# Seven block products in place of eight for the gate and up products of ten FFN column pairs

**Trace summary.** The page is one execution under the profiler, slowest core; times in us unless marked ns, Lnnn a source line. Parts: engine busy times, 40 slices in busy tenths (PEclk is TensorE's granted clock), DMA queues, the critical chain, the costliest instruction groups (busy, mean ns, idle before and its releaser), DMA issues. The chain is left out here.

```text
span 1408.8 us, 17324 instructions; the slowest of 8 cores (1391.1 to 1408.8 us)
## 1 busy us (share of the span) xinstructions
PE 1297.3 (92%) x6790; PEld 1099.4 (78%) x6790; DVE 712.0 (51%) x1075; ACT 481.0 (34%) x843; POOL 239.0 (17%) x244
## 2 busy tenths in 40 slices
PE   2899999999999999999998878899997898978997
PEld 2688777778888888888886667688987786878997
DVE  6534343434252524344477773644443574467874
ACT  3521111111111121202155553434243443466773
POOL 3510110101101011101005362000003341120100
PEclk9999999999999999999999897989999685588999
DMA  6211133333311514111122432211126554455882
GB/s 194 65 46 48 51 75 62 71 64 66 72 49 45 119 45 121 45 46 59 61 90 61 135 60 84 69 63 53 33 89 173 168 167 149 139 184 181 288 262 78
DMA packets 45388, 138.40 MB, mean 98 GB/s; under 512 B 10075, under 2 KB 13837, under 8 KB 44211
## 3 DMA queue, kind: packets, MB, share of 16 engines
q1 hardware_dynamic: 31280, 110.12, 24.5%
q0 software_dynamic: 9184, 20.06, 7.5%
q10 hardware_dynamic: 4844, 7.12, 2.0%
HBM read 130.17 MB, written 9.75 MB: 99 GB/s over the span
## 5 line engine op out<-in xcount | busy, mean ns | idle before, releaser
L639 PE MATMUL ps<-h,w_hi 128*128 128x512 f32 (+3 forms) x864 | 343.0, 397 | 26.7 <-DVE h L717 24.6
L640 PE MATMUL ps<-h,w_hi 128*128 128x512 f32 (+3 forms) x864 | 340.1, 394 | 0.0
L641 PE MATMUL ps<-h,w_lo 128*128 128x512 f32 (+3 forms) x864 | 338.0, 391 | 0.0
L604 DVE TENSOR_TENSOR w_lo<-w_raw,w_hi 128x1024 fp32r<-128x1024 f32 (+1 forms) x209 | 264.1, 1269 | 118.5 <-ACT w_hi L598 116.9
L598 ACT ACTIVATE w_hi<-w_raw 128x1024 fp32r<-128x1024 f32 (+1 forms) x209 | 215.7, 1041 | 189.2 <-PE ps L641 150.4
L639 PEld LDWEIGHTS ps<-h,w_hi 128*128 128x128 f32 x864 | 164.9, 191 | 66.0 <-issue 26.9
L641 PEld LDWEIGHTS ps<-h,w_lo 128*128 128x128 f32 x864 | 164.8, 191 | 36.0
L640 PEld LDWEIGHTS ps<-h,w_hi 128*128 128x128 f32 x864 | 164.9, 191 | 35.0
L639 PE MATMUL ps<-u_hi,w_hi 128*128 128x512 f32 x352 | 139.7, 397 | 4.5 <-issue 3.1
L1512 POOL TENSOR_TENSOR gate_f<-gate_f,rinv_columns 128x512 f32<-128x512 f32 x44 | 57.0, 1295 | 485.7 <-ACT gate_f L1623 485.7
L640 PE MATMUL ps<-u_lo,w_hi 128*128 128x512 f32 x352 | 138.7, 394 | 0.0
(11 more groups left out here) (325 smaller groups left out, 2005.8 us busy)
## 6 DMA issues: line engine op xcount, KB each, us to landing
w_raw<-w_chunks SPq DMA_DIRECT2D x201, 512.0 KB, 4.4
x_quarter<-x_t POOLq DMA_DIRECT2D x4, 1024.0 KB, 9.1
x_quarter<-x_t ACTq DMA_DIRECT2D x3, 1024.0 KB, 14.9
bias_rows<-bias_row POOLq DMA_DIRECT2D x3, 1024.0 KB, 46.1
w_raw<-w_chunks SPq DMA_DIRECT2D x8, 384.0 KB, 4.4
bias<-bias_rows POOLq DMA_DIRECT2D x8, 256.0 KB
cache_rows<-cache_b ACTq DMA_DIRECT2D x4, 384.0 KB, 4.0
bias<-bias_rows POOLq DMA_DIRECT2D x8, 160.0 KB
```

What stands on the lines that cost most here:

```text
L604: dve.tensor_tensor(lo_of[at][:, 0:w], raw_of[raw][:, 0:w], hi_of[at][:, 0:w].bitcast(F32), ALU.subtract).then_inc(w_lo_done, 1)
L639: pe.matmul(out, hi[:, n, :], r_hi, start=(n == 0), stop=False)
L640: pe.matmul(out, hi[:, n, :], r_lo, start=False, stop=False)
L641: last = pe.matmul(out, lo[:, n, :], r_hi, start=False, stop=(n == tiles - 1))
```

**Timings so far.**

- time, three runs (us): 1407.4, 1412.01, 1415.42; median 1412.01
- profiled execution, span of its slowest core: 1408.8 us (the eight cores: 1391.1 to 1408.8)
- the execution's own time: the span of its slowest core, 1408.8 us
- TensorE busy: 1297.3 us (92%)
- VectorE busy: 712.0 us (51%)
- ScalarE busy: 481.0 us (34%)
- GpSimd busy: 239.0 us (17%)
- stretch of the first FFN: about 24 to 760 us

**Task.**

```python
def rmsnorm(x, g):
    xf = x.astype(jnp.float32)
    y = xf * lax.rsqrt(jnp.mean(jnp.square(xf), axis=-1, keepdims=True) + EPS)
    return (y * g.astype(jnp.float32)).astype(x.dtype)

def half_ffn(x, pre_g, post_g, w_gate, w_up, w_down):
    h = rmsnorm(x, pre_g)
    u = jax.nn.silu(h @ w_gate) * (h @ w_up)
    return x + 0.5 * rmsnorm(u @ w_down, post_g)

def layer_prompt(x, p, rel_bias):
    x = half_ffn(x, p['ffn1_pre_g'], p['ffn1_post_g'], p['ffn1_w_gate'], p['ffn1_w_up'], p['ffn1_w_down'])
    h = rmsnorm(x, p['mix_pre_g'])
    qa, ka, va, logf, qb, kb, vb, ga, gb = in_projection(h, p['w_in'], p['b_f'])
    ...
```

**Patch.** Each of the last ten column pairs is treated as a 2x2 block product: two blocks of 128 FFN columns, two blocks of 512 features, two blocks of 512 tokens. It is formed from seven products of blocks (Winograd's form), each of 12 matmuls, where eight were formed before. Four of the seven weight factors are sums of blocks, formed by GpSimd; four of the seven activation factors are sums of blocks of `h`, formed and split once, after the first pair. The products are added partly in PSUM and partly by VectorE and ScalarE. For this `h` is normalized by VectorE after the first pair (8 operations for each quarter of the tokens), and gate and up no longer need the reciprocal root. The first pair takes one token half after the other. Weights are split in units of 128 x 512 for these products. The nine small products of the bias tables move from between the pairs to the end of the FFN, and the order of the work there changes.

```diff
     last = FFN_ITERS - 1
-    for i in range(last):
-        for f in (2 * i, 2 * i + 1):
-            for half in range(2):
-                s += [("gate1", f, half)] + ([("pre_sum", 2 * half), ("pre_sum", 2 * half + 1)] if f == 0 else [])
-                s += [("gate_scale", f, half), ("up1", f, half)]
-            if 4 <= f < 5 + len(BIAS_PIECES):
-                s += [("bias", f - 4)]
-        if i:
-            s += [("down1", i - 1, m, half) for m in range(KD) for half in range(2)]
-
-
+    for half in range(2):
+        s += [("gate1", 0, half), ("up1", 0, half), ("pre_sum", 2 * half), ("pre_sum", 2 * half + 1)]
+        s += [("gate_scale", 0, half), ("up_scale", 0, half)] + ([("norm", 0), ("norm", 1)] if half else [])
+        s += [("gate1", 1, half), ("up1", 1, half), ("gate_scale", 1, half), ("up_scale", 1, half)]
+    s += [("norm", 2), ("norm", 3), ("t_sum", 1), ("t_sum", 3), ("t_sum", 2), ("t_split", 1), ("b_split", 1)]
     down = lambda i, half: [("down1", i, m, half) for m in range(KD)]
-    wide = lambda half: [[(kind, f, half)] + ([("gate_scale", f, half)] if kind == "gate1" else [])
-                         for f in (2 * last, 2 * last + 1) for kind in ("gate1", "up1")]
-    s += sum(wide(0), []) + down(last - 1, 0) + down(last, 0)
-    g0, u0, g1, u1 = wide(1)
-    s += g0 + [("post_sum", 0)] + u0 + [("post_sum", 1), ("post_row", 0)] + g1 + [("post_row", 1), ("mix_high", 0)] + u1
+    both = lambda i: [("down1", i, m, half) for m in range(KD) for half in range(2)]
+    first = both(0)
+    s += first[:2] + [("t_sum", 4), ("t_split", 2), ("t_split", 3)] + first[2:] + [("t_split", 4), ("b_split", 2), ("b_split", 3)]
+
+    win = lambda kind, i: [("win", kind, i, r) for r in range(7)]
+    for i in range(1, FFN_ITERS):
+        s += win("gate", i) + (both(i - 1) if 1 < i < last else []) + win("up", i)
+
+    s += down(last - 1, 0) + down(last, 0)
     first, second = down(last - 1, 1), down(last, 1)
-    s += first[:4] + [("mix_high", 1), ("mix_square", 0)] + first[4:] + [("mix_square", 1)] + second[:2]
-    s += [("mix_sum", 0)] + second[2:4] + [("mix_sum", 1), ("mix_row", 0)] + second[4:] + [("mix_row", 1)]
+    s += first[:2] + [("post_sum", 0)] + first[2:4] + [("post_sum", 1), ("post_row", 0)] + first[4:6]
+    s += [("post_row", 1), ("mix_high", 0)] + first[6:] + second[:4]
+    s += [("mix_high", 1), ("mix_square", 0)] + second[4:] + [("mix_square", 1)]
+    s += [("bias", n) for n in range(len(BIAS_PIECES) + 1)]
+    s += [("mix_sum", 0), ("mix_sum", 1), ("mix_row", 0), ("mix_row", 1)]
     ka = lambda p: [("key", "a", p, 0, part) for part in range(2)]
     va = lambda n: [("value", "a", n, t) for t in range(KD)]
     s += [ka(0)[0], ("post_sum", 2), ("post_sum", 3), ka(1)[0], ("post_row", 2), ka(2)[0], ("post_row", 3), ("mix_high", 2),
@@ -261,7 +262,9 @@
...
+WIN_BANK = (0, 1, 3, 2, 0, 2, 3)
+WIN_LAST = (1, 4, 5, 6)
...
+        if step[0] in ("gate1", "up1"):
+            bank = 4 * step[2] + 2 * step[1] + (step[0] == "up1")
+        elif step[0] == "pre_sum":
+            bank = (step[1] + 4) % 6
+        elif step[0] == "win":
+            if step[3] == 0:
+                base = 4 - base
+            bank = base + WIN_BANK[step[3]]
+            who = "act" if step[3] == 4 and step[1] == "gate" else "dve"
+        elif step[0] == "down1" and step[1] < FFN_ITERS - 2:
+            if step[2:] == (0, 0):
+                base = 4 - base
+            bank = base + (2 * step[2] + step[3]) % 4
+            who = "dve" if step[1] else "act"
+        else:
...
+        def unit_parts(u):
+
+            if isinstance(u.what, tuple):
+                _, kind, i, r = u.what
+                f0, f1 = (raw_of[RAW_SLOTS.slot[n]] for n in PRODUCTS[u.what].chunks)
+                lower, upper = slice(0, HCH), slice(HCH, CH)
+                src = {0: f0[:, lower], 1: s_tmp[:, 1, :], 2: s_tmp[:, 0, :], 3: s_tmp[:, 1, :], 4: f0[:, upper],
+                       5: f1[:, upper], 6: s_tmp[:, 0, :]}[r]
+                return [(src, lambda planes: half_of(planes, u.halves[0]))]
...
+        def pool_factor_sums(pool, step):
+            for no in SPLITS[step]:
+                u = UNITS[no]
+                if not isinstance(u.what, tuple) or u.what[3] not in (0, 3):
+                    continue
+                n0, n1 = PRODUCTS[u.what].chunks
+                f0, f1 = raw_of[RAW_SLOTS.slot[n0]], raw_of[RAW_SLOTS.slot[n1]]
+                lower, upper = slice(0, HCH), slice(HCH, CH)
+                first = f_sum_no(u.what[:3] + (2,))
+                unit = lambda r: WIN_UNIT[u.what[:3] + (r,)].n
+                if u.what[3] == 0:
+                    if first == 1:
+                        pool.wait_ge(normed, 4)
+                        pool.wait_ge(emptied["dve"], PRODUCTS["gate1", 1, 1].empty)
+                    else:
+                        pool.wait_ge(w_lo_done, no)
+                    wait_raw(pool, n0)
+                    wait_raw(pool, n1)
+                    pool.tensor_tensor(s_tmp[:, 0, :], f1[:, lower], f1[:, upper], ALU.add).then_inc(f_sums, 1)
+                    pool.wait_ge(f_sums, first)
+                    pool.tensor_tensor(s_tmp[:, 1, :], s_tmp[:, 0, :], f0[:, lower], ALU.subtract).then_inc(f_sums, 1)
+                else:
+                    pool.wait_ge(w_lo_done, unit(2) + 1)
+                    pool.tensor_tensor(s_tmp[:, 0, :], f0[:, upper], s_tmp[:, 1, :], ALU.subtract).then_inc(f_sums, 1)
+                    pool.wait_ge(f_sums, first + 2)
+                    pool.tensor_tensor(s_tmp[:, 1, :], f0[:, lower], f1[:, lower], ALU.subtract).then_inc(f_sums, 1)
...
+        FACTOR = {0: (0, 0), 4: (1, 0), 6: (1, 1)}
+        T_BLOCK = {1: 0, 2: 1, 3: 2, 5: 3}
+
+        def pe_win(pe, step):
+
+            one, u, r = PRODUCTS[step], WIN_UNIT[step], step[3]
+            pe.wait_ge(w_lo_done, u.n + 1)
+            if step[2] == 1 and step[1] == "gate":
+                pe.wait_ge(t_ready, (3, 3, 3, 4, 6, 6, 7)[r])
+            if r in (4, 5, 6):
+                n = WIN_STEPS.index(step[:3] + (0,))
+                if r == 4:
+                    pe.wait_ge(win_copied, n + 1)
+                else:
+                    pe.wait_ge(win_read, 2 * n + r - 4)
+            elif one.before is not None:
+                pe.wait_ge(emptied[one.before.who], one.before.empty)
+            hi, lo = (half_of(planes, u.halves[0]) for planes in (hi_of, lo_of))
+            out = bank_of(step, HALF)
+            for k in range(4):
+                if r in FACTOR:
+                    top, half = FACTOR[r]
+                    r_hi, r_lo = (h[:, 4 * top + k, a, half * HALF:(half + 1) * HALF] for a in range(2))
+                else:
+                    r_hi, r_lo = (blk[T_BLOCK[r]][:, k, a, :] for a in range(2))
+                at = slice(k * P, (k + 1) * P)
+                pe.matmul(out, hi[:, at], r_hi, start=(r < 4 and k == 0), stop=False, skip_group_check=True)
+                pe.matmul(out, hi[:, at], r_lo, start=False, stop=False, skip_group_check=True)
+                last = pe.matmul(out, lo[:, at], r_hi, start=False, stop=(r in WIN_LAST and k == 3), skip_group_check=True)
+            last.then_inc(mm_done, 1)
+
...
+        def dve_win(dve, step):
+            _, kind, i, r = step
+            n = win_no(step)
+            dve_u_low(dve, step)
+            if r in (0, 2):
+                return
+            src = product(dve, step, HALF)
+            bank = PRODUCTS[step].bank
+            if r == 1:
+                dve.wait_ge(win_copied, n + 1)
+                dve.tensor_tensor(w_sum[:, 0, :], w_sum[:, 0, :], src, ALU.add).then_inc(emptied["dve"], 1)
+            elif r == 3:
+                dve.wait_ge(emptied["dve"], PRODUCTS[step[:3] + (1,)].empty)
+                dve.tensor_tensor(w_sum[:, 1, :], w_sum[:, 0, :], src, ALU.add).then_inc(win_read, 1)
+                dve.wait_ge(win_read, 2 * n + 1)
+                if kind == "gate" and i > 1:
+                    dve.wait_ge(gate_scaled, 4 + 3 * (i - 2) + 1)
+                if kind == "up":
+                    dve.wait_ge(u_lo_done, 4 * i - 1)
+                dve.tensor_tensor(g_blk[:, 3, :] if kind == "gate" else u_f[:, 0, :], w_sum[:, 1, :],
+                                  bank_of(step[:3] + (2,), HALF), ALU.add).then_inc(win_read, 1)
+            elif r == 4:
+                if kind == "up":
+                    dve.wait_ge(emptied["act"], PRODUCTS["win", "gate", i, 4].empty)
+                    dve.wait_ge(u_lo_done, 4 * i)
+                    dve.tensor_tensor(u_f[:, 1, :], src, g_blk[:, 0, :], ALU.mult).then_inc(emptied["dve"], 1)
+            else:
+                if kind == "gate" and i > 1:
+                    dve.wait_ge(gate_scaled, 4 + 3 * (i - 2) + r - 3)
+                if kind == "up":
+                    dve.wait_ge(u_lo_done, 4 * i + r - 4)
+                dst = g_blk[:, {5: 2, 6: 1}[r], :] if kind == "gate" else u_f[:, r - 5, :]
```

(224 more changed lines are left out.)

295 lines of the change are left out of this document (185 added, 110 removed).

**Estimate beforehand.** The prediction took TensorE to set the time in the first FFN. Its terms, 1412 - 53 - 6 + 12 + 12 + 10, summed to 1387 us; it predicted 1386 us, range 1364 to 1408.

**After the run.** The kernel now needs 14.5% more time.

With the change the kernel takes 1615.54 us (median of four runs, 1611.71 to 1618.51) against 1410.59 us before (median of four runs, the three above and one of 1409.16 us beside these): a ratio of 1.1446, 95% interval 1.1411 to 1.1481. It is slower by 205 us. In some executions the cores of one half of the chip show a lower granted clock and take longer; such executions are left out of every median here.

A forecast was written before the change was run, and what follows sets the result against it.

The forecast's parts named there:

- gets the bias products: End of the FFN: the first half's norm chain loses three wide products (16 us) and takes these; 12 us more waiting.
- The saving: Ten column pairs of the first FFN: 240 gate and up matmuls fewer at 0.222 us each, 53 us, all on the path.
- The start: Before the pairs: later second token half returns about 6 us; VectorE's normalization, sums and splits cost 12 us of waiting.
- The pairs: Column pairs with seven products: added work of VectorE, ScalarE and GpSimd fits beside them; 0.5 us on 20 sets, 10 us.
- The mechanism that I named: In the pairs: late second chunk, split waiting for GpSimd's two sums (2.6 us), then the addition the sixth product needs.
- The end of the FFN: Between the norms, where TensorE already waits: the first half's norm chain loses its fillers, 12 us more of waiting.
- My way to the other side: In the pairs: chunk, GpSimd sum and split delay every set 3 us, 50 us more, 1437 us; slower had chance 0.10.

**Why the prediction was wrong.**

I predicted 1386 us with 0.80 for faster, from 53 us of matmuls saved against 28 us of new waits. It took 1615.5 us.

**The main cause.** The step that failed is the one at the end of the FFN, where the first half's norm chain "gets the bias products" for the fillers that it loses. It took them for work of TensorE alone, 7.1 us of matmuls, and put what hangs on them, their writes, at nothing, without a reason. Each of the six pieces of the bias tables is written to DRAM by a transfer that GpSimd issues; one of 1 MB takes 45 us to land, and GpSimd issues the next only then. Between the column pairs, with wide products for TensorE in between, this cost nothing. In a row at the end of the FFN, ahead of norm work of both VectorE and GpSimd, it cost 165 us: with the writes cut to 4 of 128 rows, and only the later read fitted to that, the kernel took about 1450.5 us in place of 1615.5. The kernel before, with only its bias steps put in a row, took 1581.5 us in place of 1413.9. The page of before had the price, in KB and us to landing:

```profile
bias_rows<-bias_row POOLq DMA_DIRECT2D x3, 1024.0 KB, 46.1
```

I did not ask what the change puts behind it. Nor is it a matter of buffers: with one for each piece the time stayed at 1616.6 us, since GpSimd's own issues last until 1016 us either way. The changed kernel with its bias steps left between the pairs was not run.

**The saving.** I put 53 us on 240 matmuls fewer. That was right, and slightly too little. 240 matmuls went. The pace comes out better from long stretches than from the 10 us window that I used. Windows of before:

```profile
24.00:101.00 77.00, 70.90 (x284) 56.33 (x284) 40.90 (x45) 27.67 (x30) 32.50 (x30) 0.96 0.18 51
```

```profile
101.00:700.00 599.00, 599.00 (x2597) 484.68 (x2596) 243.73 (x317) 99.09 (x126) 59.77 (x51) 1.00 0.27 65
```

The second gives 599 / 2597, 0.2307 us a matmul, so 240 are 55 us and not 53.

**The start.** I put 12 us of waiting for the normalization and the block sums of `h` against 6 won by the order of the token halves, 6 in all. By 101 us the kernel before had begun 284 matmuls; after, 321 by 137 us. At 0.2307 us each those 37 more are 8.5 us, so 27.5 us are lost. The list of VectorE was as I described it and ran from 78 to 118 us, 40 us in place of my 36. But I let the down product of the first pair cover 21 us of it. It can't: its evictions wait for the whole normalization, its input (`u`) stands behind half of it (TensorE waits 11.9 us for it), and behind such waits TensorE runs for a while at the lower of its two clocks (granted clock 0.86 in this stretch, 0.96 before). With short bias writes and 28 of the 32 normalizing operations left out, the pairs began 12.1 us earlier.

**The pairs.** I put 0.5 us on each of 20 sets of seven products, 10 us. Between 137 and 740 us 2435 matmuls took 603 us; at 0.2307 they are 562, so 41 us are lost. The mechanism that I named (chunk, sums, split, addition) shows as 9.5 us in two waits for VectorE's sums. Eight waits for weight splits of under 1 us each are 5.4 us more. The largest part I had not seen: the copies of the caches from DRAM to DRAM, at the same pair in both kernels, delay a weight chunk, and TensorE waits 16.6 us for it. A load of 512 KB issued beside them took 24.0 us to land, where the median of such loads is 4.5 us. In the kernel before one took 28.1 us there, and TensorE waited for nothing. With the copies moved into the attention the stretch of the seven products was 17.7 us shorter. These waits are 31.5 of the 41 us. The other 9.5 us are in the matmuls themselves, busy for 571.5 us where the pace gives 562, at a granted clock of 0.98 in place of 1.00; how much of it is clock was not worked out.

**The end of the FFN.** I put 12 us more of waiting on it, for the lost fillers. With short bias writes, the last 99 us before the first key product is evicted (738 to 837 us) hold 268 matmuls, 62 us, so 37 are lost; before, from 700 to 800 us, 370 in 100 us, 85 us, so 15. That is 22 us more: the direction was right, the size nearly double. The longest single wait there, 10.0 us, is for VectorE's addition of a down product to `acc`.

The sum closes: 1411 - 55 + 27.5 + 41 + 22 is 1446 with short writes (1450 measured), and with the 165 us of the writes 1611 (1615.5 measured). So even without the writes the three losses, 90 us, outweigh the 55 us saved. That the seven products are worth nothing in themselves is not shown: from 400 to 500 us, where no chunk was late, they ran at 427 matmuls in 100 us, before 438. My way to the other side, 3 us lost on every set of seven products and 1437 us, named the wrong place.

**What to carry to other kernels.**

When a change moves a step, price all that hangs on it: the transfer that it issues, how long until that lands, how many buffers stand between, and which engine's list it heads. A step that is free where the engines have other work around it can cost its whole latency times its count in a row, and more buffers don't help where the issuing engine itself is held. A transfer's time to landing on the page of the kernel before is such a price, even where nobody waits for it there.

**What the runs showed of the hardware.**

GpSimd, issuing writes of up to 1 MB as 512 rows of up to 2 KB, gets to its next issue only when the write before has landed: with a buffer for each piece, issues at 817.9, 854.4, 899.6, 924.6, 970.4 and 1015.7 us, with no wait of the program between them that was still open, and the writes took 14.9 to 45.6 us to land. Instructions of other kinds pass: in the kernel before GpSimd multiplied at 178.2 us, 3.6 us after an issue, and came to its next issue at 208.8 us. Behind the sixth write, the smallest, four small indirect loads were issued 0.3 us later and were not held. With 16 rows in a write, issues follow each copy at once. What holds it (room for descriptors, or something else) was not told apart. ScalarE issued four loads of 1 MB in 3.2 us, at 740.2 us, without being held; these were loads, of another shape.

These writes are slow in themselves: 14.8 us for 256 KB, 24.8 for 512 KB, 34.8 for 768 KB and 44.9 us for 1 MB, which is 23 GB/s. The window while only they run, after (its last figures are the DMA share and GB/s):

```profile
950.00:960.00 10.00, 0.00 (x0) 0.00 (x0) 0.00 (x0) 0.00 (x0) 0.00 (x0) 0.50 0.24 25
```

The Trainium skill, "DMA: Bandwidth & Descriptors", in the section "Why a DMA increments its semaphore by 16 and not by 1", states that a transfer is spread over the largest number of engines, up to 16, that divides the slowest dimension of both sides. Here that dimension is the four heads, so it would be four of 16 engines; the share of 0.24 in this window agrees. That another order of the dimensions would be faster was not run.
